# Folding a kernel's opening into the block of its input projection

### What does this kernel compute?

```python
def rms_norm(x, g):
    xf = x.astype(jnp.float32)
    y = xf * lax.rsqrt(jnp.mean(xf * xf, axis=-1, keepdims=True) + RMS_EPS)
    return (y * g.astype(jnp.float32)).astype(x.dtype)

def modulate(h, shift, scale):
    return h * (1.0 + scale) + shift

def first_block(x, c, ctx, c_ctx, mod_w, mod_b, norm1_g, ...):
    ...
        m_x = [m[:, None, :] for m in jnp.split(jax.nn.silu(c) @ mod_w[l] + mod_b[l], 6, axis=-1)]
        m_c = jnp.split(jax.nn.silu(c_ctx) @ mod_w[l] + mod_b[l], 6, axis=-1)

        h_x = modulate(rms_norm(x, norm1_g[l]), m_x[0], m_x[1])
        h_c = modulate(rms_norm(ctx, norm1_g[l]), m_c[0], m_c[1])
        z_x = split_cols(h_x @ w_in[l])
        z_c = split_cols(h_c @ w_in[l])
        ya_c, ya_x = rwkv_mixer(z_c, z_x, ...)
        yb_c, yb_x = na_mixer(z_c, z_x, ...)
        x = x + m_x[2] * branch_merge(z_x[9], z_x[10], ya_x, yb_x, proj_a[l], proj_b[l], w_out[l])
        h2_x = modulate(rms_norm(x, norm2_g[l]), m_x[3], m_x[4])
        x = x + m_x[5] * moe(h2_x, router_w, router_bias, moe_w1[l], moe_w3[l], moe_w2[l])
    ...

def reference(...):
    x = first_block(x, c, ctx, c_ctx, mod_w, mod_b, norm1_g, ...)
    return second_block(x, ...)      # two layers: four mixers, their merge, PEER experts
```

### What was edited?

The stage `opening` and its barrier go. Its four parts (loads, TensorE, ScalarE, VectorE) become the `head` that each engine runs at the start of the block of `linear`. In them:

- x, ctx and the small constants are loaded first, then the 8 mod_w tiles in the order 4 to 7, 0 to 3, and then w_in; the first tiles of w_in and of the remaining mod_w, and constants that are used later, come after that, and so do `cond_row` and its silu.
- The stationary operand of the conditioning products is 64 columns wide, two of them filled and the others zero. Even channel blocks write PSUM partitions 0 to 63, odd ones 64 to 127, so that the two sums lie on two column halves of the array. A product with a two-column matrix ("pair") transposes and adds them, tile by tile.
- VectorE adds the eight blocks of squares, and one product with ones is left of eight.
- The gains are made from the first four tiles, the shifts added when the last four are done.
- Three warming products at the start of `linear` go, and all jobs of the first w_in tile advance together, channel block by channel block.

```diff
@@ -193,7 +193,7 @@
     return [(src[:, k, :], halves[:, 0, k, :], halves[:, 1, k, :]) for k in range(KT)]
 
-def linear(C, name, tiles, jobs, kt=KT, extra=None, pairs=(), ahead=(), lead=None, loaded=0, ring=RING, beside=None):
+def linear(C, name, tiles, jobs, kt=KT, extra=None, ahead=(), lead=None, head=None, ring=RING, beside=None):
...
@@ -228,19 +228,19 @@
         with nc.Block() as block:
             @block.sync
             def _(sp):
+                head[0](S, sp)
                 for n, src in enumerate(tiles):
                     old = n - ring
-                    if n < loaded:
-                        continue
-                    if old >= 0:
+                    if old < 0:
+                        sp.wait_ge(S["mod_product"], MOD_AT[n])
+                    else:
 
                         if halves[old]:
                             S.wait(sp, "low", nth[old] + 1)
                         if plain[old]:
                             S.wait(sp, "product", last[old])
                     sp.dma_start(C.ring[:, n % ring, :], src).then_inc(S[f"loaded{n % ring}"], 16)
-                    if beside is not None:
-                        beside[0](S, sp, n)
+                    beside[0](S, sp, n)
                 for dst, src in ahead:
 
                     sp.dma_start(dst, src).then_inc(S["ahead"], 16)
@@ -248,33 +248,33 @@
 
             @block.tensor
             def _(pe):
+                def term(j, k):
+                    tile, c0, cols, turned, acts, t0, n, _, _, _ = jobs[j]
+                    w = [w2[:, nth[tile] % 2, i, :].rearrange("p (k c) -> p k c", k=kt)[:, k, c0:c0 + cols]
+                         for i in range(2)]
+                    x = [acts[i][:, k, t0:t0 + n] for i in range(2)]
+                    a, b = (w, x) if turned else (x, w)
+                    return split_product(pe, where(j), a, b, k == 0, k == kt - 1)
+
+                head[1](S, pe)
                 at = -1
-                keep_busy(pe, C, C.bank[NB - 1][:, :], 3)
-                S.wait(pe, "acts_low", len(pairs))
-                for j, (tile, c0, cols, turned, acts, t0, n, _, _, _) in enumerate(jobs):
+                for js in [of_tile[0]] + [[j] for j in range(len(of_tile[0]), len(jobs))]:
+                    tile = jobs[js[0]][0]
                     if tile != at:
                         at = tile
                         arrived(pe, tile)
-                        if halves[tile]:
-                            pe.wait_ge(S["low"], nth[tile] + 1)
-                    if j >= NB:
-
-                        S.wait(pe, out_of[by[j - NB]], upto[by[j - NB]][j - NB])
+                        pe.wait_ge(S["low"], nth[tile] + 1)
+                    for j in js:
+                        if j >= NB:
+
+                            S.wait(pe, out_of[by[j - NB]], upto[by[j - NB]][j - NB])
                     for k in range(kt):
-                        if j == 0 and lead is not None:
+                        if not tile:
                             pe.wait_ge(S["acts_low"], k + 1)
-                        if isinstance(acts, tuple):
-                            w = [w2[:, nth[tile] % 2, i, :].rearrange("p (k c) -> p k c", k=kt)[:, k, c0:c0 + cols]
-                                 for i in range(2)]
-                            x = [acts[i][:, k, t0:t0 + n] for i in range(2)]
-                            a, b = (w, x) if turned else (x, w)
-                            ins = split_product(pe, where(j), a, b, k == 0, k == kt - 1)
-                        else:
-                            w = C.ring[:, tile % ring, :].rearrange("p (k c) -> p k c", k=kt)[:, k, c0:c0 + cols]
-                            x = acts[:, k, t0:t0 + n]
-                            a, b = (w, x) if turned else (x, w)
-                            ins = pe.matmul(where(j), a, b, start=(k == 0), stop=(k == kt - 1))
-                    ins.then_inc(S["product"], 1)
+                        for j in js:
+                            ins = term(j, k)
+                            if k == kt - 1:
+                                ins.then_inc(S["product"], 1)
 
             @block.scalar
             def _(act):
@@ -287,11 +287,9 @@
                     for c in COLUMNS:
                         act.activation(w2[:, i % 2, 0, c], C.ring[:, n % ring, c], ACT.Copy).then_inc(S["high"], 1)
 
-                split_high(S, act, pairs)
-                if split_at:
-                    high(0)
-                if lead is not None:
-                    lead[0](S, act)
+                head[2](S, act)
+                high(0)
+                lead[0](S, act)
                 for n in range(len(tiles)):
 
                     if halves[n] and nth[n] + 1 < len(split_at):
@@ -311,11 +309,9 @@
                                                 w2[:, i % 2, 0, c].bitcast(F32), ALU.subtract)
                     ins.then_inc(S["low"], 1)
 
-                split_low(S, dve, pairs)
-                if split_at:
-                    low(0)
-                if lead is not None:
-                    lead[1](S, dve)
+                head[3](S, dve)
+                low(0)
+                lead[1](S, dve)
                 for n in range(len(tiles)):
                     if halves[n] and nth[n] + 1 < len(split_at):
                         low(nth[n] + 1)
@@ -338,116 +333,119 @@
 
 MOD_FIRST = 8
+MOD_PLACE = (0, 1, 2, 3, 4, 5, 2, 3)
+MOD_AT = (1, 2, 7, 8)
 MOD_REST = 16
 W_IN = 22
 W_RING = 4
 
-def opening(C, A, consts, mod, M, g1, gc, xT, xc, xn, square):
...
+def opening(C, A, consts, mod, M, g1, gc, xT, xc, xn, T):
+
+    early, late = consts
+    HALF = MOD_FIRST // 2
+    order = [(n + HALF) % MOD_FIRST for n in range(MOD_FIRST)]
+    row, rstd, acc, cond, squares = T["row"], T["rstd"], T["acc"], T["cond"], T["squares"]
+    side = lambda i: slice(64 * i, 64 * i + 64)
+
+    def loads(S, sp):
+        for dst, src in ((M["cond"][:, :, :], A["cond"]), (M["bias"][:, :], A["mod_b"])):
+            sp.dma_start(dst, src).then_inc(S["small"], 16)
+        sp.dma_start(xc[:, :, :], A["ctxT"]).then_inc(S["x"], 16)
+        for dst, src in early:
+            sp.dma_start(dst, src).then_inc(S["x"], 16)
+        for n, t in enumerate(order):
+            if n >= RING:
+                sp.wait_ge(S["mod_product"], MOD_PLACE[n] + 1)
+            sp.dma_start(C.ring[:, MOD_PLACE[n], :], A["mod_w"][t]).then_inc(S[f"mod_loaded{n}"], 16)
+
+    def sums(S, pe):
+        def tile(n):
+            pe.wait_ge(S[f"mod_loaded{n}"], 16)
+            S.wait(pe, "mod_row", n - 3)
+            w = C.ring[:, MOD_PLACE[n], :].rearrange("p (k c) -> p k c", k=KT)
+            for k in range(KT):
+                ins = pe.matmul(C.bank[n % 4][side(k % 2), 0:256], cond[:, k, :], w[:, k, :], start=(k < 2),
+                                stop=(k >= KT - 2))
+            ins.then_inc(S["mod_product"], 1)
+
+        def turn(n):
+            pe.wait_ge(S["mod_row"], n + 1)
+            for i in range(2):
+                at = 2 * (n % HALF) + i
+                ins = pe.matmul(C.bank[4 + n // HALF][:, 2 * at:2 * at + 2], row[:, (2 * n + i) * P:(2 * n + i + 1) * P], T["pair"],
+                                start=True, stop=True)
+            ins.then_inc(S["turned"], 1)
+
+        pe.wait_ge(S["silu"], 1)
+        tile(0)
+        tile(1)
+        pe.wait_ge(S["squares_added"], KT - 1)
+        pe.matmul(C.bank[6][:, :], C.sq["ones"], acc, start=True, stop=True).then_inc(S["square_sum"], 1)
+        for n in range(2, MOD_FIRST):
+            tile(n)
+            if n == 2:
+                pe.wait_ge(S["pair"], 1)
+            turn(n - 2)
+        turn(MOD_FIRST - 2)
+        turn(MOD_FIRST - 1)
+
+    def rows(S, act):
+        def taken(n):
+            act.wait_ge(S["mod_product"], n + 1)
+            act.activation(row[:, n * 256:(n + 1) * 256], C.bank[n % 4][:, 0:256], ACT.Copy).then_inc(S["mod_row"], 1)
+
+        act.wait_ge(S["small"], 32)
+        act.wait_ge(S["cleared"], 1)
+        act.activation(cond[:, :, 0:2], M["cond"][:, :, :], ACT.Silu).then_inc(S["silu"], 1)
+        act.wait_ge(S["x"], 16 * (len(early) + 1))
+        for k in range(KT):
+            if k >= 4:
+                act.wait_ge(S["squares_added"], max(k - 4, 1))
+            act.activation(squares[:, k % 4, 0:CTX], xc[:, k, :], ACT.Square).then_inc(S["squares"], 1)
+            act.activation(squares[:, k % 4, CTX:ALL], xT[:, k, :], ACT.Square).then_inc(S["squares"], 1)
+        act.activation(T["table"], C.eps[3], ACT.Sqrt).then_inc(S["table"], 1)
+        taken(0)
+        taken(1)
+        act.wait_ge(S["square_sum"], 1)
+        act.activation(rstd, C.bank[6][:, :], ACT.Sqrt, scale=1.0 / D, bias=C.eps[0]).then_inc(S["root"], 1)
+        for n in range(2, MOD_FIRST):
+            taken(n)
+
+    def gains(S, dve):
+        dve.memset(cond, 0.0).then_inc(S["cleared"], 1)
+        dve.wait_ge(S["x"], 16 * (len(early) + 1))
```

(87 more changed lines are left out.)

### What does the profiler show before the change?

One profiled execution on the slowest core, in us unless ns is written; L12 is line 12 of the kernel. 1 busy time (PEld: TensorE's weight loads), 2 busy tenths in 40 slices (PEclk: granted clock), 3 DMA queues, 4 the chain that ended last, 5 costly groups with the idle time before them and its releaser, 6 DMA issues. The chain is left out here.

```text
span 2995.6 us, 44180 instructions
## 1 busy us (share of the span) xinstructions
PE 2642.6 (88%) x17322; PEld 1865.7 (62%) x17322; DVE 1988.9 (66%) x4149; ACT 1177.6 (39%) x2269; POOL 658.9 (22%) x570
## 2 busy tenths in 40 slices
PE   7999888889999889998998878779999899887877
PEld 3896778778888679986553333338998655433333
DVE  3556666458999756657777677645665777767764
ACT  3334544437888554533222232225452322213222
POOL 0001000000003200004445444420000444544442
PEclk9999999989999999999999999989999999989998
DMA  7551000228999544449999999975344999999998
GB/s 276 206 228 43 2 3 3 106 114 313 369 372 377 196 171 134 155 197 373 421 418 419 421 422 421 421 322 174 125 155 197 375 421 415 417 421 422 421 422 331
DMA packets 120917, 838.89 MB, mean 280 GB/s; under 512 B 15386, under 2 KB 18236, under 8 KB 19588
## 3 DMA queue, kind: packets, MB, share of 16 engines
q0 software_dynamic: 77600, 564.43, 45.7%
q1 hardware_dynamic: 43108, 271.59, 24.2%
HBM read 834.65 MB, written 1.05 MB: 279 GB/s over the span
## 5 line engine op out<-in xcount | busy, mean ns | idle before, releaser
L3074 PE MATMUL bank<-uv_rows,z_o 128*128 128x512 f32 x872 | 433.3, 642 | 88.2 <-ACT z_o L3202 88.0
L3074 PEld LDWEIGHTS bank<-uv_rows,z_o 128*128 128x128 f32 x872 | 175.3, 206 | 323.8 <-issue 209.1
L3417 DVE CUSTOM_DVE_ANT_0 uv_rows<-uv_rows,ring 128x1024 f32<-128x1024 f32 x218 | 265.5, 1224 | 150.7 <-DMA uv_rows<-in_peer_uv,peer_index 150.6
L2954 POOL DMA_INDIRECT uv_rows<-in_peer_uv,peer_index x218 | 244.9, 1123 | 413.0 <-PE bank L3074 251.3
L3074 PE MATMUL bank<-query_weights,z_o 128*128 128x512 f32 x544 | 264.8, 635 | 55.3 <-ACT z_o L3202 55.3
L1807 DVE TENSOR_TENSOR moe_halves<-ring,moe_halves 128x1024 fp32r<-128x1024 f32 x240 | 285.7, 1222 | 29.6 <-ACT moe_halves L1731 27.2
L3196 ACT ACTIVATE peer_gelu<-peer_act 128x4 f32<-128x4 f32 (+2 forms) x134 | 27.5, 205 | 687.4 <-DVE peer_act L3417 687.4
L3074 PE MATMUL bank<-z_mg,z_o 128*128 128x512 f32 x528 | 248.4, 615 | 50.5 <-ACT z_o L3202 50.3
L1731 ACT ACTIVATE moe_halves<-ring 128x1024 fp32r<-128x1024 f32 x240 | 249.0, 1059 | 42.5 <-PE bank L161 42.2
L3202 ACT ACTIVATE z_o<-square,peer_wts 128x128 f32<-128x128 f32 x512 | 164.4, 390 | 257.0 <-DVE peer_wts L3431 227.0
L2617 DVE TENSOR_TENSOR x_weights<-ring,x_weights 128x1024 fp32r<-128x1024 f32 x116 | 140.7, 1224 | 151.8 <-ACT x_weights L2457 151.3
(11 more groups left out here) (638 smaller groups left out, 5726.3 us busy)
## 6 DMA issues: line engine op xcount, KB each, us to landing
ring<-in_moe SPq DMA_DIRECT2D x96, 1024.0 KB, 7.0
ring<-in_w_in SPq DMA_DIRECT2D x83, 1024.0 KB, 5.0
ring<-in_mod_rows SPq DMA_DIRECT2D x16, 1024.0 KB, 4.8
ring<-in_w_out SPq DMA_DIRECT2D x12, 1024.0 KB, 6.6
ring<-in_mod_w SPq DMA_DIRECT2D x8, 1024.0 KB, 11.6
ring<-in_w_branch SPq DMA_DIRECT2D x8, 1024.0 KB, 8.8
query_weights<-in_peer_wq SPq DMA_DIRECT2D x8, 1024.0 KB, 10.3
ring<-in_peer_wq SPq DMA_DIRECT2D x6, 1024.0 KB, 6.1
```

What stands on the lines that cost most here:

```text
L2954: pool.indirect_dma_start(out=row(j), out_offset=None, in_=A["peer_uv"], in_offset=bass.IndirectOffsetOnAxis(ap=index[:, g, k:k + 1], axis ...
L3074: ins = pe.matmul(bank[2 * t + c][:, :], diag[:, q % 2, i, :], row(j)[:, D + c * 512:D + (c + 1) * 512], start=(j % (PH * TOPK) == 0), sto ...
L3417: dve.tensor_tensor_reduce(u, u, xtok[:, t, :], 1.0, 0.0, ALU.mult, ALU.add, acts[:, g % 2, j % TOPK:j % TOPK + 1]).then_inc(S["dots"], 1)
```

### What were the times without the change?

| | |
|---|---|
| median of 3 runs | 3006.97 us (3004.99 to 3015.43) |
| the profiled execution, its own time | 2997.66 us |
| its span in the trace | 2995.6 us |
| busy over the span: TensorE, VectorE, ScalarE | 88%, 66%, 39% |
| TensorE busy from 30 to 40 us, 40 to 50, 50 to 60, 60 to 70 | 10.00, 8.07, 6.57, 8.09 us |
| granted TensorE clock in the same stretches | 1.00, 1.00, 0.66, 0.66 |
| TensorE busy in each 10 us from 70 to 130 us | 10.00 us |
| DMA in the first 120 us | 29.09 MB, mean 242 GB/s |

### Did it help?

New time over old: 0.992, so faster.

The kernel takes 2981.06 us (2976.61 to 2984.72, 5 runs), against 3005.69 (3004.43 to 3015.43) of the kernel before in runs beside it: ratio 0.992 (95% interval 0.9907 to 0.9934), 24.6 us faster by the medians. The execution that the trace of after shows took 2983.61 us.

A forecast was written before the change was run, and what follows sets the result against it. Until the projection's first product, TensorE was taken to bound, behind one load queue. That product at about 39 instead of 58 us, plus 1 to 2 from the first tile, less about 1, saves 19 to 20: 2987 us, range 2980 to 2997.

The forecast's parts named there:

- The halves overlap: Conditioning products in the opening: products on the two column halves overlap, giving 1.75 to 2.5 us a tile instead of 3.5.
- the forecast's stand-in from another stage: For conditioning products: 64-column products, 128x128, took 0.14 us each, against about 0.22 by half of a conditioning product.
- Then the loads bind: Opening: loads at about 0.42 MB a microsecond put the first w_in tile at about 32 us, first product about 39.
- the forecast's allowance for a late TensorE: Opening: 1 to 2 us for TensorE starting late at the lower clock, so the split starts at 33 to 34.
- If the halves did not overlap: Opening, in-between case: TensorE needs 3.5 us a tile, first product at about 45 us, time 2993 us.
- The barrier's 4.1 us go.: Between the gains' end at 48.58 and the projection's first split at 52.67: the barrier's 4.1 us are saved.
- First tile's jobs together: Start of the projection: taking the first w_in tile's jobs together saves another 1 to 2 us behind the lead.
- The size: Whole kernel: a total saving of some 19 to 20 us, giving 2987 us.

### Why the prediction came out close, and where its steps missed

The forecast was 2987 us, with 19 to 20 us saved and the first product of the projection at about 39 us; measured were 2981.06 us, 24.6 saved, and 39.26.

**The main cause** is TensorE time taken off one chain. In the opening TensorE multiplied, summed and transposed from 8.07 to 48.07 us, and the projection could not start before. With two column halves a tile of eight conditioning products takes 1.95 us instead of 3.67. Putting all products back on one half, with everything else as changed, made the first product of the projection 14.0 us later and the kernel 2996.29 us, 15.2 above the change by the medians and about 11 by the ratios to the kernel before. Summing the squares with eight products on TensorE again cost 6.2 us at that point (7.13 instead of 1.13 us of products); its 5.6 us of time are not clear of the scatter. With both, and a barrier after the opening, the first product came 21.7 us later than in the change and the kernel was back at 3002.63 us, 0.9991 of the kernel before. How exactly it came back is in part chance: its TensorE still ended the opening 6.3 us later than in the kernel before, as it starts behind the loads of x and ctx, and the first split followed that end 3.5 us sooner, for the reason given below with the barrier.

- *The halves overlap.* Right: a factor of 3.67/1.95 = 1.88, where the forecast's stand-in from another stage, products of 64 columns at 0.14 us, had said 1.6. The Trainium skill, "TensorEngine Tiling (Array Packing)", section "Theoretical Speedup", gives up to 2x for a dimension of at most 64. The trace agrees with 1.88.
- *"Then the loads bind", with the first w_in tile there at about 32 us and the first split at 33 to 34.* Half right: the two limits came out even, and the split, at 33.57 us, came as forecast in part by luck. TensorE waited for a load once, for the first tile, and then ran through with a tile every 2.41 us, 1.95 for the products and 0.46 for turning an earlier tile; the loads need about as long (1 MB at 0.42 MB a microsecond is 2.5 us), and from 9 to 36 us the queue moved 399 to 433 GB/s without a gap. The last conditioning tile landed at 31.07 us, 0.17 ahead of its first product, and the first w_in tile at 33.54, 1.5 us later than the forecast had it, just as the split began; the forecast's allowance for a late TensorE made up for that. By these rows a still faster TensorE would have won next to nothing here, and a slower one is the limit at once: with the halves undone the delay should be 8 x 1.72 = 13.8 us, and 14.0 were measured.
- *If the halves did not overlap: 3.5 us a tile, first product at about 45 us, 2993 us.* Mis-sized at the first product: with all products on one half it came at 53.3 us; the time of 2996.29 is not clear of 2993. TensorE started at 12.5 us, took 9.42 us for the first two tiles and then 4.13 for each further one, its products and the turning of an earlier tile; 3.5 us a tile falls short of both.
- *"The barrier's 4.1 us go."* They went, but most of them were not the barrier's. At the end of the old stage the engine that issues loads waited 4.3 us for a w_in tile to land that it had issued at 47.02 us. A barrier put into the changed kernel without that wait moved the first product by 2.0 us and the time by nothing that could be measured (2981.54): the first split then came 1.06 us after TensorE's end, where the kernel before took 4.60. So by the traces some 3.5 us of the gain are the wait that went; no run put it back. The change also lets the first split start before the last shifts are done, at 33.57 us, 1.05 before TensorE's end.
- *First tile's jobs together: 1 to 2 us.* From the first product to the second tile there were 12.2 us before and are 10.4 after, 1.8 less. No run undid this alone.
- *The size.* At the first product 18.9 us were won, as forecast. The timed 24.6 is more than the 20.1 to 21.1 between the change and a second trace of the kernel before. Most of the rest is the choice of executions: the traced one of the change took 2983.61 us, 2.6 above its median, and that second one of the kernel before 3003.87, 1.8 below the median of the runs beside the change. The interval of the ratio, 0.66% to 0.93%, is 20 to 28 us, so its lower end takes in what the traces show; whether more was won behind the first product, no run located.

### What carries over to other kernels?

Where few columns of the stationary operand are used and the contraction is long, give alternate blocks of it to the two column halves, and let a product that is needed anyway add the two sums: here eight products went from 3.67 to 1.95 us and the price was 0.46 us of turning per tile. Before calling an idle stretch at a stage's end a barrier, look at what the engine that issues the loads is waiting for; a load meant for the next stage can hold up the end of this one. When a chain has been cut down, look how close the next limit is: here the last loads landed 0.2 us or less before they were needed, so by these rows the next gain would have to come from them. A part's worth is best read at the first instruction that everything later waits for, where two executions of the kernel before agreed within 0.2 us, and not from whole times that scatter by ten.

### What did the runs show of the hardware that was not expected?

- The first tiles are slow although the granted clock is given as 1.00: two tiles in 5.67 us (9.42 on one half), against 3.9 (7.3) at the later pace. The chain contains that time in all kernels here. The forecast allowed 1 to 2 us for such a start and put it down to the lower clock; these rows give 1.8 us and show no lower clock there.
- The same products of the projection lasted a median 276 to 280 ns in the changed kernel and 281 to 285 in the kernel before (both traces), 280 to 281 with a barrier after the opening, though 276 to 279 with the halves, the squares and the barrier all undone. From the start of the first product to that of the last they took 176.4, 182.0, 179.9 and 174.9 us. The granted clock was 1.00 in nearly all of that stretch in both kernels. The cause was not tried.
- What the projection won in this way was lost again behind it. From the projection's last product to the last score product of the attention stage passed 62.9 us in the first trace of before and 68.3 in after. The score products themselves (first to last start) took 41.5 us in both traces of before and 45.1 in after, with TensorE longer at the lower granted clock near their beginning; with the squares back on TensorE they took 41.3, and with the products on one half 45.2. The rows of after, windows of 10 us (us, TensorE busy and count, granted clock, DMA share, GB/s), and those of before at the same place in the stage:

```profile
237.00:247.00 10.00, 6.25 (x18) 0.91 0.13 42
247.00:257.00 10.00, 10.00 (x30) 0.50 0.10 27
257.00:267.00 10.00, 9.85 (x50) 0.90 0.13 39
```

```profile
260.00:270.00 10.00, 7.41 (x15) 0.63 0.14 41
270.00:280.00 10.00, 10.00 (x49) 0.86 0.13 40
```

  In after TensorE had been busy for 6.25 of the 10 us ahead; then the granted clock was at the lower of its two levels, 0.50 (1.2 of 2.4 GHz), for all of the next 10 us, and TensorE got 30 products done where before did 49. From the first product of the projection to the MoE stage all the kernels took 595 to 600 us, so the gain of the opening came through, and these two effects nearly cancelled (5.6 us won in the projection, 5.4 lost behind it).
